# Differential scores in two pairs of PSUM banks at the end of each attention

## The chip, the cores and the metric

One Trainium2 chip, all 8 cores. Every core runs the same program on its own 2 of 16 sequences; there is no traffic between cores. The metric is the device time of one execution in microseconds, that of the slowest core.

## What is computed

One hybrid decoder layer on x of shape (16, 2048, 1024), float32, cut here to its frame:

```python
x = x + 0.5 * swiglu(rmsnorm(x, ffn1_norm), ffn1_gate, ffn1_up, ffn1_down)      # D_FF = 2816
h = rmsnorm(x, mix_norm); p = h @ w_in                 # diff q,k,v and dilated q,k,v; rope on q and k
# A: 4 differential heads, causal over all 2048 keys, v of 128 dims
s = einsum('bqhcd,bkhcd->bhcqk', q, k) * 64 ** -0.5    # c = 0, 1: two score maps for each head
attn = softmax(mask(s))[:, :, 0] - lam * softmax(mask(s))[:, :, 1]
a = rmsnorm(attn @ v, subln_gain) * (1 - lambda_init)
# B: 8 dilated sliding-window heads of 64 dims, branches (128,1), (512,4), (2048,16), merged by denominators
x = x + concat(a, b) @ w_out
x = x + 0.5 * swiglu(rmsnorm(x, ffn2_norm), ffn2_gate, ffn2_up, ffn2_down)
y = rmsnorm(x, final_norm)
```

## The kernel before

Each core runs five stages one after the other: FFN 1 of sequence 0 over all 2048 tokens; attention of sequence 0, with FFN 1 of sequence 1 as side work between its instructions; out-projection of sequence 0; attention of sequence 1, with FFN 2 of sequence 0 as side work; out-projection of sequence 1 and its FFN 2. All engines run lists written out ahead, each instruction with its semaphore waits.

**Slots.** `make_slots` makes a list of 257 slots per sequence; each engine goes through the same list in order. A slot may hold a batch `b` (the scores and exponentials of one block of keys), the value matmuls `avs` of earlier batches (two slots later, `LAG`), an item (a projection of the next unit), steps of a tile (`dpart`, `dnorm`, `dln`, `dhb`, `tt`), and side work: `side_a` and `side_b`, and squares, norms and turns. Units 0 to 3 are the dilated heads, two per unit, units 4 to 7 the differential heads. A unit of the latter has four tiles t of 512 queries with 4t + 4 blocks m of 128 keys each; so the last tile of unit 7 has m = 0 to 15, slots 232 to 247. For m = 12 to 15 only 512, 384, 256 and 128 queries are left (`c0`) and a causal mask is applied.

**Side work.** `make_side` lays the side FFN (gate, up, down and turn steps) over slots 12 to 236: `place_side` gives each slot as much as its due time asks, and the step of 3180 ns per slot that comes out is the smallest, in steps of 10, with which all of it fits. The last, down step 31, lands in slot 236 in both sequences. So slots 237 to 247 have no side matmuls. Sequence 0 has turns of h in slots 237 to 240 there (`pe_mixer_turn`, bank 7), sequence 1 the squares and scales of the last side output rows (VectorE line 2131, ScalarE line 1604).

**Banks.** PSUM has eight banks, `pb[0]` to `pb[7]`. Scores: banks 0 and 1, one per map. Side work: gate in 2, up in 3, down and turn in both. Values: 4 to 6. Items and turns: 7. The out-projection uses 0 to 3. `c2` and `c3` hold who wrote banks 2 and 3 last; `pe_side_bank` waits until that output has been read (for a down step: until VectorE's `dve_y`, line 2099).

**A differential batch.** PE (`pe_scores`, line 1256) waits until ScalarE has done the exponential of the batch before, then does two matmuls (line 1269), into banks 0 and 1. ScalarE (`act_exp`, line 1741) reads both banks with one instruction and writes P to one of four slots of PT. VectorE masks the diagonal blocks (`dve_mask`, line 1980). PE does the value matmuls (`pe_values`, line 1316), 8 for a full batch.

**The end of a tile.** After its last values VectorE copies and normalizes (lines 2027 to 2055), GpSimd takes the root (1046, 1049), VectorE scales to `hbt` (2062), PE turns it (`pe_tile_turn`, 1357), VectorE writes it to the mixed output (2068). For the last tile of unit 7 the turn stands in slot 255, behind the first 28 matmuls of the out-projection (`pe_out_begin`, line 1369); the rest of the out-projection waits for it. The turn of the tile before it stands in slot 241. The out-projection's sums are added to x by VectorE (2178); the x tiles for this come by DMA from x_mid (SP's queue: line 872 in sequence 1, issued behind the stores of line 858, in the order 4, 5, 6, 0, 1, 2, 3, 7 to 15; lines 759 and 747 in sequence 0).

Of the kernel before, what the change touches and what calls it, by code (L numbers as in the profile page):

```python
# [13 lines left out]
AF = mybir.ActivationFunctionType  # L14
# [55 lines left out]
def side_no(p, q, c):  # L70

    return 88 * p + 22 * q + c
# [37 lines left out]
class Batch:  # L110
# [3 lines left out]
    def __init__(self, n, seq, u, kind, t, diag=True, m=0, first=False, final=False):  # L114
        self.n, self.seq, self.u, self.kind, self.t = n, seq, u, kind, t
        self.diag, self.m, self.first, self.final = diag, m, first, final
        self.qs = range(1 if kind == "d1" and not diag and t == 0 else 0, 4)
        self.c0 = 128 * max(0, m - 4 * t)
        self.masked = kind != "df" or m >= 4 * t
        self.masks = 0  # L120
        self.tile = None

# [65 lines left out]
BATCHES, TILES = [], []  # L188
# [114 lines left out]
def side_order(p):  # L303

    out = []
    for q in range(4):
        for c in range(NCH):
            out += [("gate", q, c), ("up", q, c)]
            for g, grp in enumerate(GROUPS):
                if c == min(grp[-1] + 1, NCH - 1):  # L310
                    downs = [("down", q, 8 * g + k) for k in range(8)]
                    if g == NG - 1 and q < 3:
                        t = 4 * q + 4
                        downs = [("turn", q + 1, t), ("turn", q + 1, t + 1)] + downs[:4] + [("turn", q + 1, t + 2)] + \
                            downs[4:6] + [("turn", q + 1, t + 3)] + downs[6:]
                    out += downs
    return out
# [34 lines left out]
def make_side(p, mine):  # L352

    order = side_order(p)
    step = 2500
    while True:
        where = place_side(mine, order, step)
        if where is not None:
            break
        step += 10  # L360
    tn = 2 if p == 0 else 4
    if p == 0:
        for t in range(4):
            mine[2 + t].square.append((tn, t))
        mine[5].hb, mine[6].hb, mine[10].hb = [(tn, 0)], [(tn, 1)], [(tn, 2), (tn, 3)]
        mine[10].side_b, mine[11].side_b = [("turn", 0, 0), ("turn", 0, 1)], [("turn", 0, 2), ("turn", 0, 3)]
    for q in range(3):
        t = 4 * q + 4
        for k, c in enumerate((12, 13, 17, 18)):
            mine[where["up", q, c]].square.append((tn, t + k))  # L370
        for k, c in enumerate((12, 13)):
            mine[where["up", q, c] + 2].hb.append((tn, t + k))
        for k in range(2):
            mine[where["turn", q + 1, t + k]].hb.append((tn, t + 2 + k))
    freed = []
    for a in order:
        i = where[a]
        if a[0] == "up" and (a[1], a[2]) < (3, NCH - 3):
            mine[i].gate_up.append(side_no(p, a[1], a[2]) + 3)
        if a[0] == "up":  # L380
            mine[i].down += freed[:2]
            del freed[:2]
        if a[0] == "down" and a[2] % 8 == 7:
            freed += [side_no(p, a[1], c) + 6 for c in GROUPS[a[2] // 8] if (a[1], c) < (3, NCH - 6)]
    for j in range(8):
        mine[UNIT7 + 4 + 3 * j].w_out.append(j)
    if p == 0:
        at = 0
        for t in range(NT):
            sq = UNIT7 + 2 + 3 * t // 2 if t < 12 else where["down", 3, 24 + 2 * (t - 12) + 1] + 1  # L390
            at = max(at + 1, sq + 2)
            mine[sq].square.append((3, t))
            mine[at].hb.append((3, t))
            mine[at + 1].turn.append((3, t))
    else:
        for t in range(NT):
            i = where["down", t // 4, 24 + 2 * (t % 4) + 1]
            mine[i + 1].fsquare.append(t)
            mine[i + 3].fscale.append(t)
# [3 lines left out]
for p_ in range(NSEQ):  # L403
    make_side(p_, SLOTS[p_])
# [29 lines left out]
def end_of(seq, u):  # L434

    return seq * NB + sum(len(unit_batches(seq, v)) for v in range(u + 1))


def build_nc():
# [90 lines left out]
    PT = U16[:, 34816:38912].rearrange("p (s h t) -> p s h t", s=4, h=2)  # L530
# [27 lines left out]
    pall = es.enter_context(nc.psum_tensor("pall", [128, 8, 512], F32))  # L558
    pb = [pall[:, i, :] for i in range(8)]
# [12 lines left out]
    def sem(name):  # L572
        return es.enter_context(nc.semaphore(name))
# [29 lines left out]
    act_lam, act_sin, act_pj, act_e = sem("act_lam"), sem("act_sin"), sem("act_pj"), sem("act_e")  # L603
# [649 lines left out]
            e.wait_ge(dve_t2, it.r - 1)  # L1253
        e.matmul(pb[rot_bank(it)], lhsT=perm[:], rhs=qraw[:, it.r % 2, :], start=True, stop=True).then_inc(pe_rot, 1)

    def pe_scores(e, b):
        Q, K = QK[b.u % 2][:, 0, :], QK[b.u % 2][:, 1, :]
        if b.n >= 1:
            e.wait_ge(act_e, b.n)
        if b.n == end_of(b.seq, b.u) - len(unit_batches(b.seq, b.u)):  # L1260
            e.wait_ge(pool_add, b.seq * 64 + 8 * (b.u + 1))
            if b.u == 0:

                e.wait_ge(act_pj, b.seq * 96 + 12)
        if b.kind == "df":
            w = 512 - b.c0
            for c in range(2):
                ps = slice(64 * c, 64 * c + 64)
                ins = e.matmul(pb[c][:, 0:w], lhsT=K[ps, b.m * 128:(b.m + 1) * 128],  # L1269
                               rhs=Q[ps, b.t * 512 + b.c0:(b.t + 1) * 512], start=True, stop=True)  # L1270
        else:
            for q in b.qs:
                for h in range(2):
                    ps = slice(64 * h, 64 * h + 64)
                    if b.kind == "d16":
                        r = 4 * b.t + q
                        kv, qv = K[ps, r:r + 2033:16], Q[ps, r * 128:(r + 1) * 128]
                    elif b.kind == "d4":
                        k0 = 512 * (b.t - (not b.diag)) + q
                        kv, qv = K[ps, k0:k0 + 509:4], resid4(Q[ps, :], b.t, q)  # L1280
                    else:
                        k0 = 128 * (4 * b.t + q - (not b.diag))
                        kv, qv = K[ps, k0:k0 + 128], natural(Q[ps, :], 4 * b.t + q, 128)
                    ins = e.matmul(pb[h][:, q * 128:(q + 1) * 128], lhsT=kv, rhs=qv, start=True, stop=True)  # L1284
        ins.then_inc(pe_s, 1)
# [108 lines left out]
    def pe_side_bank(e, user):  # L1394

        kind, n = user["kind"], user["n"]
        if kind == "gate":
            e.wait_ge(dve_tg, n + 1)
        elif kind == "up":
            e.wait_ge(dve_aT, NIT + n + 1)  # L1400
        elif kind == "down":
            e.wait_ge(dve_y, n + 1)
        else:
            e.wait_ge(act_hT, n + 1)
# [70 lines left out]
    def pe_attention(e, seq):  # L1475
        c7 = {"tt": 16 * seq, "item": 0, "turn": 0}
        c2, c3 = {"kind": "turn", "n": NT - 2}, {"kind": "turn", "n": NT - 1}
        for s in SLOTS[seq]:
            b = s.b
            if b is not None:  # L1480
                pe_scores(e, b)
            if s.tt is not None and s.tt.u == 7 and s.tt.t == 3:
                pe_out_begin(e, seq, c2, c3)
            for a in s.side_a:
                pe_side(e, seq, a, c2, c3)
            for _, t in s.turn:
                pe_mixer_turn(e, t, c7)
            if s.after_turn:
                for b in s.avs:
                    pe_values(e, b)  # L1490
            if s.begin is not None:
                pe_item(e, s.begin, c7, 0)
            if s.item is not None:
                pe_item(e, s.item, c7, s.part)
                if s.item.u > 0:
                    c7["item"] = s.item.n + 1
                elif seq == 0 and s.item.k < 2:
                    pe_turn(e, 1, NT - 2 + s.item.k)
            if s.rot is not None and s.rot.u == 0:
                pe_rotate(e, s.rot)  # L1500
            if not s.after_turn:
                for b in s.avs:
                    pe_values(e, b)
            if s.tt is not None:
                pe_tile_turn(e, s.tt, c7)
            for a in s.side_b:
                pe_side(e, seq, a, c2, c3)
# [228 lines left out]
    def act_exp(e, b):  # L1736
        lo, hi = (0, 512 - b.c0) if b.kind == "df" else (128 * b.qs[0], 512)
        e.wait_ge(pe_s, b.n + 1)
        if b.n >= 4:
            e.wait_ge(pe_av, b.n - 3)  # L1740
        e.activation(out=PT[:, b.n % 4, :, lo:hi], in_=pall[:, 0:2, lo:hi], func=AF.Exp,  # L1741
                     scale=0.125).then_inc(act_e, 1)

    def act_tile_x(e, b):
# [562 lines left out]
```

## Time and profile before

| what | value |
|---|---|
| time, median of 3 runs | 2865.76 us (2864.77 to 3244.54) |
| profiled execution | 2865.51 us, span of its slowest core (core 7) 2864.0 us |
| spans of the cores | 2851.3 to 2864.0 us |
| mean granted TensorE clock of the cores | 0.992 to 0.996 |
| PE, VectorE, ScalarE, GpSimd busy | 97%, 55%, 36%, 30% of the span |

The span runs from the first to the last instruction of one core; the time has a microsecond or two around it. Busy PE is matmuls with modelled ends that overlap. Times in rows are microseconds from the start of core 7's span; of its sequences the first ends its attention near 1404, the second near 2331.

### The profile page before, as it was taken

Reading aid. Unit: us, or ns where it says so; the run is one execution under the profiler, and the core shown is the slowest. Engines: PE = TensorE matmul, PEld = TensorE weight load, DVE = VectorE, ACT = ScalarE, POOL = GpSimd, SP = SyncE. Lnnn points to the kernel's source line nnn. Section 1 sums busy time; section 2 is a strip of 40 time slices with the busy share of each in tenths; the row PEclk is TensorE's granted clock in tenths of the full one; section 3 lists DMA queues with packets and bytes.
Section 4 is the critical chain, followed back from the end, with each engine's and each line's share of the span. In section 5 each row is a group of like instructions: output and inputs, shape, how many; then the busy total and the mean of one; then the engine's idle time right before and its main releaser. Section 6 shows DMA issues by size and latency. Waiting matters only on the chain.

```text
span 2864.0 us, 56054 instructions; the slowest of 8 cores (2851.3 to 2864.0 us)
## 1 busy us (share of the span) xinstructions
PE 2765.1 (97%) x18464; PEld 1364.0 (48%) x18464; DVE 1579.3 (55%) x2467; ACT 1040.1 (36%) x1529; POOL 859.9 (30%) x1230
## 2 busy tenths in 40 slices
PE   6999999999999999998899999999999989999998
PEld 3444444455544545454445554454545444444444
DVE  4356425578776455545546878646464554224326
ACT  4111115544444434435424444344443345111114
POOL 0010010545445353534224554343443310010010
PEclk9999999999999999999999999999999999999999
DMA  8364064565566565665372445345424560011012
GB/s 211 81 119 106 19 133 142 148 132 138 140 166 155 125 175 132 190 165 175 122 229 80 132 117 179 93 125 164 127 95 160 140 203 1 30 67 38 8 60 118
DMA packets 139109, 353.74 MB, mean 124 GB/s; under 512 B 38960, under 2 KB 46768, under 8 KB 137520
## 3 DMA queue, kind: packets, MB, share of 16 engines
q0 software_dynamic: 68352, 207.14, 29.6%
q1 hardware_dynamic: 41040, 126.73, 13.1%
q10 hardware_dynamic: 29440, 16.27, 2.1%
q8 instruction: 161, 2.64, 0.4%
q14 instruction: 116, 0.95, 0.1%
HBM read 335.38 MB, written 79.69 MB: 145 GB/s over the span
## 4 chain that ended last, share of the span: by engine, by line
PE 86%; DVE 4%; issue 3%; DMA 3%; ACT 2%; POOL 1%; ACTq 0%; DVEq 0%; SPq 0%; POOLq 0%
PE pall L1438 10%; PE pall L1152 10%; PE pall L1160 10%; PE pall L1413 10%; PE pall L1422 10%; PE pall L1175 9%; PE pall L1232 7%; PE pall L1237 4%; PE pall L1369 4%; PE pall L1316 4%; PE pall L1269 3%; PE pall L1334 2%; PE pall L1284 2%; DMA x_sb<-w_mid 1%; PE pall L1345 1%
## 5 line engine op out<-in xcount | busy, mean ns | idle before, releaser
L1741 ACT ACTIVATE U<-pall 128x1024 bf16<-128x1024 f32 (+1 forms) x472 | 440.6, 933 | 420.9 <-PE pall L1269 319.8
L1852 DVE TENSOR_TENSOR U<-U,pall 128x512 bf16<-128x512 f32 x176 | 121.0, 688 | 433.6 <-PE pall L1160 423.0
L1657 ACT ACTIVATE U<-pall 128x512 f32<-128x512 f32 x176 | 105.1, 597 | 689.4 <-PE pall L1152 689.4
L1438 PE MATMUL pall<-x_sb 128*128 128x512 bf16 x1408 | 343.7, 380 | 11.5 <-ACT x_sb L1622 6.3
L1413 PE MATMUL pall<-x_sb 128*128 128x512 bf16 x1408 | 336.7, 382 | 6.3 <-DMA x_sb<-w_mid 6.1
L1152 PE MATMUL pall<-hT,U 128*128 128x512 bf16 x1408 | 335.8, 382 | 5.7 <-DVE hT L1831 5.7
L1422 PE MATMUL pall<-x_sb 128*128 128x512 bf16 x1408 | 334.2, 380 | 0.0
L1160 PE MATMUL pall<-hT,U 128*128 128x512 bf16 x1408 | 332.9, 379 | 0.0
L984 POOL TENSOR_TENSOR U<-U 128x512 bf16<-128x512 f32 x128 | 195.4, 1529 | 402.9 <-DVE U L1959 318.2
L1175 PE MATMUL pall<-U 128*128 128x512 bf16 x1408 | 307.3, 379 | 0.0
L2074 DVE SCALAR_TENSOR_TENSOR x_sb<-x_sb,pall 128x512 f32<-128x512 f32 x176 | 120.6, 685 | 286.5 <-ACT x_sb L1613 286.2
L2099 DVE SCALAR_TENSOR_TENSOR x_sb<-pall,x_sb 128x512 f32<-128x512 f32 x256 | 174.1, 685 | 156.9 <-PE pall L1438 154.8
L1232 PE MATMUL pall<-hT,U 128*128 128x512 bf16 x1024 | 247.6, 381 | 1.6 <-DVE x_sb L2178 1.1
L1843 DVE SCALAR_TENSOR_TENSOR x_sb<-pall,x_sb 128x512 f32<-128x512 f32 x256 | 175.7, 690 | 99.9 <-PE pall L1175 90.9
L1152 PEld LDWEIGHTS pall<-hT,U 128*128 128x128 bf16 x1408 | 137.9, 98 | 172.1 <-issue 9.7
L1160 PEld LDWEIGHTS pall<-hT,U 128*128 128x128 bf16 x1408 | 138.0, 98 | 166.8 <-issue 1.1
L1175 PEld LDWEIGHTS pall<-U 128*128 128x128 bf16 x1408 | 137.2, 98 | 163.1 <-issue 0.3
L972 POOL TENSOR_TENSOR U<-junk,U 128x512 f32<-128x512 bf16 x112 | 136.2, 1216 | 245.3 <-ACT junk L1683 239.2
L1413 PEld LDWEIGHTS pall<-x_sb 128*128 128x128 bf16 x1408 | 124.9, 98 | 158.7 <-issue 29.0
L1422 PEld LDWEIGHTS pall<-x_sb 128*128 128x128 bf16 x1408 | 124.2, 98 | 150.4 <-issue 19.3
L1438 PEld LDWEIGHTS pall<-x_sb 128*128 128x128 bf16 x1408 | 120.7, 97 | 156.5 <-issue 41.3
L2085 DVE TENSOR_TENSOR x_sb<-x_sb,pall 128x512 bf16<-128x512 f32 x176 | 120.4, 684 | 129.1 <-PE pall L1422 127.8
(133 smaller groups left out, 3436.4 us busy)
## 6 DMA issues: line engine op xcount, KB each, us to landing
x_sb<-w_mid POOLq DMA_DIRECT2D x528, 256.0 KB, 4.8
x_sb<-x_mid SPq DMA_DIRECT2D x53, 512.0 KB, 10.5
x_mid<-x_sb SPq DMA_DIRECT2D x44, 512.0 KB, 4.0
x_sb<-x SPq DMA_DIRECT2D x38, 512.0 KB, 7.8
w_mid<-U SPq DMA_DIRECT2D x66, 256.0 KB, 8.5
U<-w_mid POOLq DMA_DIRECT2D x66, 256.0 KB, 3.8
U<-w_in POOLq DMA_DIRECT2D x48, 256.0 KB, 4.5
U<-v_mid ACTq DMA_DIRECT2D x16, 512.0 KB, 5.4
```

The costliest lines, as they stand in the source:

```text
L972: e.tensor_tensor(out=t1b[:, k, :], in0=qraw[:, k, :], in1=CS[:, 0, tq * 512:(tq + 1) * 512], op=ALU.mult).then_inc(pool_t1, 1)
L984: e.tensor_tensor(out=rope_dst(it), in0=rope_src(t1b[:, k, :], it), in1=rope_src(t2b[:, k, :], it), op=ALU.add).then_inc(pool_add, 1)
L1152: ins = e.matmul(pb[k], lhsT=wg_r[:, c % NWG, dc, :], rhs=hT[:, dc, ts], start=dc == 0, stop=dc == 7)
L1160: ins = e.matmul(pb[2 + k], lhsT=wu_r[:, c % NWG, dc, :], rhs=hT[:, dc, ts], start=dc == 0, stop=dc == 7)
L1175: ins = e.matmul(pb[4 + yi % 4], lhsT=aT[:, cc % 8, b * 128:(b + 1) * 128], rhs=wd_r[:, cc % 6, dh * 512:(dh + 1) * 512], start=cc == grp[ ...
L1232: ins = e.matmul(bank, lhsT=w[:, dc, :], rhs=hT[:, dc, tq * 512:(tq + 1) * 512], start=dc == 0, stop=dc == 7)
L1413: ins = e.matmul(pb[2], lhsT=wgq[:, n % 3, dc, :], rhs=hTq[:, dc, :], start=dc == 0, stop=dc == 7)
L1422: ins = e.matmul(pb[3], lhsT=wuq[:, n % 3, dc, :], rhs=hTq[:, dc, :], start=dc == 0, stop=dc == 7)
L1438: ins = e.matmul(pb[2 + k % 2], lhsT=aTq[:, n % 8, b * 128:(b + 1) * 128], rhs=wdq[:, n % 6, dh * 512:(dh + 1) * 512], start=c == grp[0], ...
L1741: e.activation(out=PT[:, b.n % 4, :, lo:hi], in_=pall[:, 0:2, lo:hi], func=AF.Exp, scale=0.125).then_inc(act_e, 1)
L1843: e.scalar_tensor_tensor(out=xs, in0=pb[4 + yi % 4], scalar=0.5, in1=xs, op0=ALU.mult, op1=ALU.add).then_inc(dve_y, 1)
L2099: e.scalar_tensor_tensor(out=xs, in0=pb[2 + k % 2], scalar=0.25, in1=xs, op0=ALU.mult, op1=ALU.add).then_inc(dve_y, 1)
```

## The change

Each batch gets a `bank`, 0 unless set. `make_side` sets it for the batches behind the last slot that holds side work: 2 on odd slots, 0 on even ones, so slots 237, 239, ... 247 use banks 2 and 3, slots 238, 240, ... 246 banks 0 and 1. `pe_scores` waits for the exponential before the previous one where the bank differs from that of the batch before, and for banks 2 and 3 also for the last side outputs in them; the matmuls and the exponential take their bank from the batch. 11 batches per sequence change, 22 in all.

```diff
@@ class Batch, __init__
         self.masked = kind != "df" or m >= 4 * t
+
+        self.bank = 0
         self.masks = 0
@@ make_side
             freed += [side_no(p, a[1], c) + 6 for c in GROUPS[a[2] // 8] if (a[1], c) < (3, NCH - 6)]
+    for i, s in enumerate(mine):
+        if i > max(where.values()) and s.b is not None:
+            s.b.bank = 2 * (i % 2)
     for j in range(8):
@@ pe_scores
-    def pe_scores(e, b):
+    def pe_scores(e, b, c2, c3):
         Q, K = QK[b.u % 2][:, 0, :], QK[b.u % 2][:, 1, :]
-        if b.n >= 1:
+        before = BATCHES[b.n - 1] if b.n >= 1 else None
+        if before is not None and before.seq == b.seq and before.bank != b.bank:
+            e.wait_ge(act_e, b.n - 1)
+            if b.bank == 2:
+                pe_side_bank(e, c2)
+                pe_side_bank(e, c3)
+        elif before is not None:
             e.wait_ge(act_e, b.n)
...
-                ins = e.matmul(pb[c][:, 0:w], lhsT=K[ps, b.m * 128:(b.m + 1) * 128],
+                ins = e.matmul(pb[b.bank + c][:, 0:w], lhsT=K[ps, b.m * 128:(b.m + 1) * 128],
                                rhs=Q[ps, b.t * 512 + b.c0:(b.t + 1) * 512], start=True, stop=True)
@@ pe_attention
-                pe_scores(e, b)
+                pe_scores(e, b, c2, c3)
@@ act_exp
-        e.activation(out=PT[:, b.n % 4, :, lo:hi], in_=pall[:, 0:2, lo:hi], func=AF.Exp,
+        e.activation(out=PT[:, b.n % 4, :, lo:hi], in_=pall[:, b.bank:b.bank + 2, lo:hi], func=AF.Exp,
                      scale=0.125).then_inc(act_e, 1)
```

The order of instructions is the same on every engine; what differs is a wait. On PE, the end of slot 236 and slot 237 of the first sequence before (1438 is a side down step, 1316 values, 1269 scores, 1448 a turn of h):

```order
L1438 MATMUL pall<-x_sb 128x512 [waits dve_y]
L1438 MATMUL pall<-x_sb 128x512 x5
L1316 MATMUL pall<-U 128x129 [waits act_e]
L1316 MATMUL pall<-U 128x129 x7
L1269 MATMUL pall<-U 128x512 [waits act_e]
L1269 MATMUL pall<-U 128x512
L1448 MATMUL pall<-ident,x_sb 128x128 [waits act_pj,dve_tt,act_hT,dve_hb]
```

And after, where lines 1449, 1327, 1280 and 1459 are the same four:

```order
L1449 MATMUL pall<-x_sb 128x512 [waits dve_y]
L1449 MATMUL pall<-x_sb 128x512 x5
L1327 MATMUL pall<-U 128x129 [waits act_e]
L1327 MATMUL pall<-U 128x129 x7
L1280 MATMUL pall<-U 128x512 [waits act_e,dve_y]
L1280 MATMUL pall<-U 128x512
L1459 MATMUL pall<-ident,x_sb 128x128 [waits act_pj,dve_tt,act_hT,dve_hb]
```

The score stands where it stood; it gained the wait for `dve_y`, and its wait for `act_e` (the names are without their counts) asks for one exponential fewer. The same holds for every second score up to slot 247; those between have the lower count alone.

## Rows read from the trace of the kernel before

**Rows 1.** The page: the chain by engine, and the costliest group of ScalarE.
```profile
PE 86%; DVE 4%; issue 3%; DMA 3%; ACT 2%; POOL 1%; ACTq 0%; DVEq 0%; SPq 0%; POOLq 0%
...
L1741 ACT ACTIVATE U<-pall 128x1024 bf16<-128x1024 f32 (+1 forms) x472 | 440.6, 933 | 420.9 <-PE pall L1269 319.8
```
**Rows 2.** Line 1269, whole span: what PE sat idle for before it (us, times).
```profile
  ACT U L1741: 9.4, 14
```
**Rows 3.** Timeline, second tail: start us, us, engine, line, operation, [idle before <-releaser].
```profile
2324.14 0.39 PE L1269 MATMUL pall<-U 64*128 64x512 bf16 x2 [0.76 <-ACT U L1741]
...
2324.68 1.02 ACT L1741 ACTIVATE U<-pall 128x1024 bf16<-128x1024 f32 x1 [0.69 <-PE pall L1269]
```
**Rows 4.** Timeline, first tail, slots 240 and 241.
```profile
1391.21 1.02 ACT L1741 ACTIVATE U<-pall 128x1024 bf16<-128x1024 f32 x1 [0.46 <-PE pall L1269]
...
1392.13 1.01 ACT L1622 COPY hT<-pall 128x1024 bf16<-128x1024 bf16 x1
...
1392.48 0.39 PE L1269 MATMUL pall<-U 64*128 64x512 bf16 x2
...
1392.81 0.63 PE L1316 MATMUL pall<-U 128*128 128x129 bf16 x8
1393.03 1.03 ACT L1741 ACTIVATE U<-pall 128x1024 bf16<-128x1024 f32 x1
...
1393.28 0.38 PE L1357 MATMUL pall<-ident,hbt 128*128 128x128 bf16 x4
```
**Rows 5.** Timeline, first tail, from the exponential of m = 12 to the out-projection.
```profile
1398.17 1.02 ACT L1741 ACTIVATE U<-pall 128x1024 bf16<-128x1024 f32 x1 [0.69 <-PE pall L1269]
...
1402.83 0.29 DVE L1980 TENSOR_TENSOR U<-U,maskb 128x256 bf16<-128x256 bf16 x1 [0.62 <-ACT U L1741]
...
1403.27 0.27 PE L1316 MATMUL pall<-U 128*128 128x129 bf16 x2 [0.40 <-DVE U L1980]
...
1403.93 6.20 PE L1369 MATMUL pall<-U 128*128 128x512 bf16 x28 [0.38 <-issue]
```
**Rows 6.** Timeline, second tail, slots 236 to 241.
```profile
2311.36 0.69 DVE L2099 SCALAR_TENSOR_TENSOR x_sb<-pall,x_sb 128x512 f32<-128x512 f32 x1 [1.03 <-PE pall L1438]
...
2312.11 1.02 ACT L1741 ACTIVATE U<-pall 128x1024 bf16<-128x1024 f32 x1
...
2313.03 1.05 ACT L1604 ACTIVATE junkq<-x_sb 128x1024 bf16<-128x1024 f32 x1
...
2316.87 0.69 DVE L2062 TENSOR_TENSOR hbt<-hb,sz 128x512 bf16<-128x512 f32 x1 [1.05 <-POOL sz L1049]
...
2318.79 0.61 PE L1269 MATMUL pall<-U 64*128 64x512 bf16 x2 [0.34 <-ACT U L1741]
...
2320.17 0.54 PE L1357 MATMUL pall<-ident,hbt 128*128 128x128 bf16 x4
```
**Rows 7.** Timeline, end of the second attention: out-projection, then the last tile's hbt and turn.
```profile
2330.69 7.89 PE L1369 MATMUL pall<-U 128*128 128x512 bf16 x28 [0.34 <-issue]
...
2337.61 0.69 DVE L2062 TENSOR_TENSOR hbt<-o_b,sz 128x512 bf16<-128x512 f32 x1 [1.70 <-POOL sz L1049]
...
2338.67 0.38 PE L1357 MATMUL pall<-ident,hbt 128*128 128x128 bf16 x4
```
**Rows 8.** Line 872, the x loads of sequence 1; timeline, the first use of them.
```profile
L872 SPq DMA_DIRECT2D x_sb<-x_mid x16: 340/516/2089, 2320.5 to 2332.6; - x16
...
DMA to landing us min/median/max: 6.1/13.5/26.4
...
2340.34 2.48 DVE L2178 TENSOR_TENSOR x_sb<-pall,x_sb 128x512 f32<-128x512 f32 x4 [0.70 <-PE pall L1369]
```
**Rows 9.** Window of the first tail: busy us by engine, PEclk, DMA share, GB/s.
```profile
1386.00:1392.00 6.00, 5.60 (x46) 4.27 (x44) 3.09 (x3) 5.21 (x7) 1.61 (x2) 0.50 0.92 282
```
**Rows 10.** Timeline, second out-projection, two blocks of 16 matmuls.
```profile
2347.36 5.30 PE L1369 MATMUL pall<-U 128*128 128x512 bf16 x16
...
2352.95 3.62 PE L1369 MATMUL pall<-U 128*128 128x512 bf16 x16
```

## The prediction

> **What bounds the kernel now.** I read the page first, then what waits around the score matmuls, then the timeline of the two stretches that the change touches, then the granted clock there. PE holds 86% of the chain that ended last, so the 420.9 us that ScalarE idles before the exponentials [rows 1] are mostly cover, not loss: almost everywhere side matmuls of the FFN stand between two scores. The one place without them is the end of each attention: the 11 batches after the last slot with side work (slots 237 to 247: keys m = 5 to 15 of the last tile of unit 7), once per sequence; I call it the tail. In the whole kernel PE waited 9.4 us at a score for an exponential, in 14 places [rows 2], and nearly all lie in the tails. In the timeline the reader is to see a loop [rows 3]: score, 0.54 us to the start of the exponential, 1.02 us of it, 0.15 us to the next score. That is 1.71 us for each batch, of which ScalarE works 1.02 and idles 0.69, waiting for the score.
>
> **The change part by part.** No instruction is added, removed or moved; only the banks and waits of 22 batches change. Before, score n waits for exponential n-1; now for n-2, and where it goes to banks 2 and 3 also for VectorE to have read the last side outputs out of them.
>
> *The new period.* With two pairs of banks score n+1 is computed under exponential n, so ScalarE sets the pace if PE is quicker. Instructions of this size that stand back to back on ScalarE start 0.91 us apart though each lasts 1.02: exponential at 1391.21, copy at 1392.13, exponential at 1393.03 [rows 4]; I take 0.92. PE needs 0.33 us from score to values and 0.47 us for the 8 value matmuls (1392.48, 1392.81, 1393.28) [rows 4], 0.80 in all. The wait through one pair of banks asks for 1.02 + 0.15 + 0.54 = 1.71 us per two batches, 0.86 each. So the pace is 0.92 us instead of 1.71: 0.79 us less for each full batch that nothing else holds. By the Trainium skill (ScalarE: Activation LUTs, What ACT_TABLE_LOAD costs) an activation with constant scale and bias lasts 186 ns plus 0.833 ns an element and neighbours overlap by some 93 ns, an estimate of 0.95 us for 1024 elements. The rows show 0.91 to 0.92; by the page's figures the gain would be about 0.3 us smaller.
>
> *First sequence.* Slots 237 to 240 still carry the turns of h, each of which waits for VectorE and ScalarE. Score m = 9 at 1392.48 stands just behind values and turns, so its exponential (1393.03) does not move. Then comes the turn of the tile (1393.28, some 0.25 us on PE), then score 10 at about 1393.5, no longer waiting: exponential 10 at 1394.05, 11 at 1394.97, 12 at 1395.89, against 1398.17 before [rows 5]: 2.3 us.
>
> *The last batches.* The values of m = 12 to 15 wait for a mask of VectorE (0.29 us) and stand ahead of later scores. Counted from the start T of exponential 12 the out-projection came at T + 5.76 before (1398.17 to 1403.93 [rows 5]). After: mask 12 is done and values 12 start at T + 1.02 + 0.11 + 0.29 + 0.15 = T + 1.57; their 8 matmuls end at T + 2.02; then score 15, its exponential at T + 2.41 (0.38 long), its mask, its values at T + 3.34 and the out-projection 0.66 later (1403.27 to 1403.93 [rows 5]), T + 4.00. That is 1.76 us less; here the masks, not the banks, end last. First sequence: 2.3 + 1.75 = 4.05 us.
>
> *Second sequence.* Score 5 is the first on banks 2 and 3 and now waits for VectorE's read of the last down output, which ends at 2311.36 + 0.69 = 2312.05 [rows 6]: score at 2312.20, exponential at 2312.74 where it was 2312.11, 0.6 us late. Only values 3 and score 6 are queued behind it on PE, so that is the whole price. (In the first sequence the same lateness lies under the wait for the turns.) Behind exponential 5 stands a square (1.05 us long [rows 6]; 0.92 to its start, 1.04 to the next), so exponential 6 is at 2314.70, 7 at 2315.62, 8 at 2316.54, 9 at 2317.46. The turn of the tile waits for hbt, whose chain over VectorE and GpSimd does not move and ends at 2316.87 + 0.69 = 2317.56 [rows 6]. Where PE waits for hbt at the end, it starts 0.37 us after it (2338.30 to 2338.67 [rows 7]). So the turn is at 2317.93, score 10 at 2318.2, exponential 10 at 2318.75, 11 at 2319.67, 12 at 2320.59; before, 12 stood at 2324.68 [rows 3] and the out-projection at 2330.69 [rows 7]. Now it comes at 2320.59 + 4.00 = 2324.6: 6.1 us.
>
> *What is late next.* Behind the scores the path is not PE: the last tile goes over VectorE, GpSimd and VectorE (hbt 2337.61) to PE (2338.67) [rows 7], beside 28 out-projection matmuls that are done by then. This chain moves with its start at its old length, so I count the gains in full. The cover that thins is DMA. In the second sequence 16 loads of x are issued from 2320.5 on whatever the change does, the shortest 6.1 us to landing, the median 13.5 [rows 8]. At about 282 GB/s [rows 9] each takes 1.86 us; the tile of block 0 is the fourth, that of block 1 the fifth: 2332.2 and 2334.0. VectorE asks at 2340.34 - 6.1 = 2334.2 [rows 8] and 1.2 us later. So 8 us of margin become 2, and GpSimd's FFN weight loads, which come behind that same tile's root, start 6 us earlier too: at worst block 1 is 1 to 2 us late. I take nothing. From there on PE sets the pace to the end, and all cores have the same tails.
>
> Sum: 4.05 + 6.1 = 10.2 us. The profiled execution took 2865.5 us (span 2864.0), the median is 2865.8. 2865.5 - 10.2 = 2855.3, from the median 2855.6; I give 2855.5. About 2% (57 us) is what a measurement tells from no change; this is 0.36%.
>
> **The rivals.**
> *A. The clock falls in the tail.* The granted clock was 0.50 in 1386 to 1392 [rows 9], and score to tile turn at 1.2 GHz took 1.38 us (2318.79 to 2320.17 [rows 6]). At that level PE would set 1.38 us a batch instead of ScalarE 0.92. From m = 8 or 9 to the end that leaves 1.2 us of gain in the first sequence and 2.6 in the second: 2865.5 - 3.8 = 2861.7. Against it: PE now idles less between scores (0.80 busy of 0.92 us, not of 1.71). The Trainium skill (TensorE: Matmul & The Clock Gate, A second HAM failure mode: psum-queue depth-cycling) speaks for it: a kernel that cycles its PSUM banks each iteration idles briefly between groups of matmuls, and its clock swings between the levels. By that rule 2861.7 would hold. The trace has such swings already with one pair of banks, at a lower density, so I keep it a minority.
> *B. The clock gains.* A denser tail may save low stretches behind it: 16 matmuls took 5.30 us at 2347.36 and 3.62 at 2352.95 [rows 10]. Two such stretches are 3 us more: 2852.3.
> *C. Late x tiles* take up to 2 us of the second gain: 2857.5.
> *D. Slower.* The second out-projection falls to 1.2 GHz for long, because its start is moved against whatever sets the clock. Price 1.68 us for each 16 matmuls [rows 10]; from 6 blocks of 16 on (10.2 / 1.68) the gain is gone, with 8 blocks (13.4) it ends at 2868.7. Before, one block was so, and PE has no gap there; little speaks for it.
> *E. Nothing comes of it,* since turns and masks hold the whole tail: 2865. Against it, PE's waits in m = 10 to 12 name the exponential alone.
>
> **How the numbers follow.** Forecast 0.74 (its own range 2853 to 2858), A 0.11, B 0.06, C 0.05, D 0.02, E 0.02. The range reaches toward A and B: 2851.5 to 2861. Nearly all cases lie within 2%: faster 0.01, same 0.98, slower 0.01.
>
> **What would show it.** In the new profile: exponentials 0.92 us apart for m = 6 to 9 and 10 to 12 of the second sequence and 10 to 12 of the first, with no idle time of ScalarE before them; the first score on banks 2 and 3 behind VectorE's down read, 0.6 us late; 4.0 us from exponential 12 to the out-projection; PE's wait for exponentials down from 9.4 us to under 3. It is wrong if starts are 1.4 us apart at a clock of 0.50 (A), if VectorE waits for a DMA at the first out blocks (C), or if the tails are shorter by 10 us and the end is not.

## The result and the profile after

The changed kernel takes 2857.05 us (median of 8 runs) against 2865.74 us for the kernel before (8 runs). The ratio is 0.9963, with a 95% interval of 0.9952 to 0.9975: 10.6 us less (7.2 to 13.8). The ratio leaves out disturbed executions, such as the slowest of each kernel, 3080 and 3245 us. The profiled execution took 2854.78 us; its cores have spans of 2838.1 to 2853.2 us, mean 2847.0, against a mean of 2857.3 before, 10.3 us less.

In this kernel lines are 5 further down ahead of `pe_scores` (GpSimd's root at 1054, the x loads at 877) and 11 behind it: 1280 are the scores, 1327 the values, 1368 the turn of a tile, 1380 the out-projection, 1449 side down steps, 1752 the exponential, 2110 VectorE's read of a side down output. The page, the chain by engine and the group that answers to [rows 1]:

```profile
PE 86%; DVE 4%; issue 3%; DMA 3%; ACT 2%; POOL 1%; ACTq 0%; DVEq 0%; SPq 0%; POOLq 0%
...
L1752 ACT ACTIVATE U<-pall 128x1024 bf16<-128x1024 f32 (+1 forms) x472 | 439.8, 934 | 412.0 <-PE pall L1280 312.1
```

At this scale nothing is to be seen: the shares are the same, and ScalarE's idle time before exponentials fell by 8.9 us out of 420.9. The view of line 1280, what PE sat idle for before a score (us, times), shows the change, against 9.4 us in 14 places [rows 2]:

```profile
  DVE x_sb L2110: 1.1, 2
  ACT U L1752: 0.8, 1
```

The old wait is all but gone. The new wait for the side outputs stands in its place twice, once per sequence, 0.57 us each. Where it went is seen in the timeline of the second tail, core 1 (start us, us, engine, line, operation, [idle before <-releaser]):

```profile
2308.30 0.69 DVE L2110 SCALAR_TENSOR_TENSOR x_sb<-pall,x_sb 128x512 f32<-128x512 f32 x1 [1.03 <-PE pall L1449]
...
2309.14 0.39 PE L1280 MATMUL pall<-U 64*128 64x512 bf16 x2 [0.57 <-DVE x_sb L2110]
...
2309.68 1.02 ACT L1752 ACTIVATE U<-pall 128x1024 bf16<-128x1024 f32 x1 [0.75 <-PE pall L1280]
...
2310.60 1.05 ACT L1615 ACTIVATE junkq<-x_sb 128x1024 bf16<-128x1024 f32 x1
...
2311.64 3.85 ACT L1752 ACTIVATE U<-pall 128x1024 bf16<-128x1024 f32 x4
...
2313.81 0.69 DVE L2073 TENSOR_TENSOR hbt<-hb,sz 128x512 bf16<-128x512 f32 x1 [1.04 <-POOL sz L1054]
...
2314.86 0.38 PE L1368 MATMUL pall<-ident,hbt 128*128 128x128 bf16 x4
2315.18 0.39 PE L1280 MATMUL pall<-U 64*128 64x512 bf16 x2
...
2315.73 4.16 ACT L1752 ACTIVATE U<-pall 128x1024 bf16<-128x1024 f32 x5 [0.23 <-PE pall L1280]
...
2320.06 0.38 ACT L1752 ACTIVATE U<-pall 128x256 bf16<-128x256 f32 x1 [0.17 <-PE pall L1280]
...
2320.99 0.27 PE L1327 MATMUL pall<-U 128*128 128x129 bf16 x2 [0.17 <-DVE U L1991]
...
2321.70 6.20 PE L1380 MATMUL pall<-U 128*128 128x512 bf16 x28 [0.45 <-issue]
```

Here the reader is to see rows "x4" and "x5" of exponentials, drawn together because ScalarE no longer idles between them, where every one stood alone with 0.69 us of idle time before [rows 3]. The starts within them are 0.90 to 0.92 us apart, except 1.02 between exponentials 8 and 9. The one gap left, at 2315.73, is the turn of the tile behind hbt.

**A number for each core.** From each core's timeline I read the length of a tail: from the start of VectorE's last read of a down output (2308.30 above) to the first matmul of the out-projection (2321.70; so 13.40 us). In the profile of before, core 7's second tail is 2311.36 [rows 6] to 2330.69 [rows 7], 19.33 us. "Clock at 1.2 GHz" is the sum of the stretches in which a core's granted clock was at the lower level, over its whole record; about 2 us of it lie behind the last instruction (35.2 is 33.1 us within the span for the kernel before, 25.2 is 23.0 for the changed one). Means of the 8 cores of the profiled executions, all kernels of the study in one table (times in us; the ratio is to the kernel before, run on the same chip, with its interval):

| kernel | first tail | second tail | clock at 1.2 GHz, whole record | ratio |
|---|---|---|---|---|
| before | 23.03 | 19.43 | 35.2 | 1 |
| after | 19.58 | 13.45 | 25.2 | 0.9963 (0.9952 to 0.9975) |
| a1_first_only | 19.47 | 19.42 | 36.9 | 0.9990 (0.9980 to 0.9999) |
| a2_second_only | 23.51 | 13.42 | 29.6 | 0.9973 (0.9962 to 0.9984) |
| b1_late | 20.15 | 15.98 | 29.7 | 0.9975 (0.9962 to 0.9989) |
| a4_swap | 19.40 | 13.59 | 25.3 | 0.9960 (0.9945 to 0.9975) |
| d1_one_wait | 19.25 | 13.42 | 24.9 | 0.9963 (0.9946 to 0.9979) |
| d2_old_one | 23.43 | 20.01 | 34.2 | 1.0000 (0.9989 to 1.0011) |
| a3_old_waits | 24.54 | 21.73 | 49.4 | 1.0012 (1.0002 to 1.0022) |
| d3_two_more_waits | 25.02 | 21.99 | 48.7 | 1.0011 (0.9999 to 1.0023) |
| c1_fill_old | 16.99 | 12.33 | 35.8 | 0.9985 (0.9972 to 0.9997) |
| c3_fill | 15.59 | 9.78 | 28.0 | 0.9969 (0.9954 to 0.9984) |
| b2_long_old | 48.23 | 38.03 | 66.0 | 1.0094 (1.0073 to 1.0116) |
| b3_long_new | 38.86 | 25.15 | 42.0 | 1.0027 (1.0017 to 1.0037) |

The last four have tails of another number of batches. Between before and after the tails lost 3.45 + 5.98 = 9.4 us of the 10.3 that the mean span lost.

### The profile page after: what moved, and what is told of

Same layout as the page of the kernel before. It is cut to its first block, busy times and chain, and to the rows that moved or that the text cites. A ratio compares the mean times of both kernels' runs of the same rounds, so it can differ in the third digit from the quotient of the medians.

```text
span 2853.2 us, 56078 instructions; the slowest of 8 cores (2838.1 to 2853.2 us)
## 1 busy us (share of the span) xinstructions
PE 2759.0 (97%) x18464; PEld 1360.5 (48%) x18464; DVE 1578.1 (55%) x2467; ACT 1039.5 (36%) x1529; POOL 859.9 (30%) x1230
## 4 chain that ended last, share of the span: by engine, by line
PE 86%; DVE 4%; issue 3%; DMA 3%; ACT 2%; POOL 1%; ACTq 0%; DVEq 0%; SPq 0%; POOLq 0%
PE pall L1449 10%; PE pall L1157 10%; PE pall L1165 10%; PE pall L1424 10%; PE pall L1180 9%; PE pall L1433 9%; PE pall L1237 6%; PE pall L1242 4%; PE pall L1327 4%; PE pall L1380 3%; PE pall L1280 3%; DMA x_sb<-w_mid 2%; PE pall L1345 2%; PE pall L1295 2%; PE pall L1356 1%
```

## The experiments

### Is the gain in the tails, and does it add up?

The change in the first sequence alone, and in the second alone:

```diff
-        if i > max(where.values()) and s.b is not None:
+        if p == 0 and i > max(where.values()) and s.b is not None:     # a1_first_only
+        if p == 1 and i > max(where.values()) and s.b is not None:     # a2_second_only
```

> Only the first sequence's tail alternates banks. I measure each tail from the start of VectorE's last down read to the first out-projection matmul (mean over 8 cores: 23.0 and 19.4 us before, 19.6 and 13.45 with the whole change). Theory P (ScalarE's pace sets the tails and their gain reaches the end one for one): tails 19.6 and 19.4, time 3 to 4 us under before. Theory K (a good part of the 10 us comes from less time at the low TensorE clock elsewhere, of which the change had 25 us per core against 35): tails the same, but the time does not follow them, near 0 or near -7. Theory S (only the second tail counts, as the first gain is used up by the stage behind it): time as before.

> Only the second sequence's tail alternates banks. Theory P: tails 23.0 and 13.45 us, time 6 us under before, and the gains of the two halves add up to the 10 us of the whole. Theory K: the sum of the two halves misses the whole by more than 3 us. Rival C (late x tiles): VectorE waits at the first out-projection sums, gain 4 us or less.

Measured: 0.9990, or 2.9 us (0.3 to 5.7), and 0.9973, or 7.7 us (4.6 to 10.9), together the 10.6 of the whole. Each interval is about 3 us wide to either side, so that they add up to the last digit is luck; the mean spans lost 3.0 and 7.0 us. In each only the tail of its own sequence is shorter, by 3.6 and 6.0 us; the other is within half a microsecond of before. The halves add up within what can be measured, and by the tails the second is worth 1.7 times the first. Theory K is out by the sum. Theory S, no gain from the first sequence, is out by the mean span, 3.0 us less, and by the time only just (0.3 us).

### Do all batches gain alike?

The alternation begins five slots later, so that six of eleven batches keep banks 0 and 1:

```diff
-        if i > max(where.values()) and s.b is not None:
+        if i > 241 and s.b is not None:
```

> The changed kernel, alternating only behind slot 241, so that the first six of the eleven batches go on with banks 0 and 1, and the last five (all with narrower matmuls, or in the diagonal part of the last tile) alternate. Theory: the five keep their short periods (0.92, 0.90, 0.96, 0.78, 0.77, and 4.2 us from the last exponential to the output projection instead of 5.8), and the others go back to 1.7; the second sequence's stretch is about 19.4 - 0.7 x 4 - 1.6 = 15.0 us, the first's about 23.0 - 4.4 = 18.6 to 20.5, since its start is bound by the turn of the tile and not by the banks; time about 2858.5, ratio 0.9975. Rival (most of the gain comes at the start of the stretch, where the full width scores are): ratio 0.999.

Measured: 0.9975; tails of 20.15 and 15.98 us. The first lies within what was expected, the second is 1 us above 15.0: its periods on banks 0 and 1 are 1.71 us, and 1.93 on cores where the clock is at 1.2 GHz. The five late batches alone give 2.9 and 3.5 us; the six early ones give the other 0.6 in the first sequence, where turns of h bind, and 2.5 in the second, where the turn of the tile and the late first score take their part. The time was 0.8 us from the forecast, the rival's 0.999 is just outside the interval.

### Does it grow with the number of batches?

Both kernels with the side work ending eleven slots earlier, so 22 batches behind it:

```diff
-SIDE_FIRST, SIDE_LAST = 12, 236
+SIDE_FIRST, SIDE_LAST = 12, 225      # b2_long_old from before, b3_long_new from after
```

> The kernel before, with the side work ending eleven slots sooner (SIDE_LAST 225 instead of 236), so that the stretch behind it has about 22 batches instead of 11. It is the base for the run with the new banks. By either theory the batches behind the side work keep the old period of 1.71 us (1.9 where a clock at 1.2 GHz meets them), so the stretch has about 38 to 42 us instead of 19.4 and 23.0. The whole: 2855 to 2885, since the same side work is packed more tightly ahead of it.

> The changed kernel with the same SIDE_LAST 225, so about 22 batches alternate between the bank pairs instead of 11. Theory (the gain is one exponential's path less for each batch, 1.71 to 0.9, save at the turns of tiles): against the run with the old banks and the same SIDE_LAST, eleven more batches give up to 11 x 0.8 = 8.8 us for each sequence, less 1 to 2 us for one more turn of a tile, so the two stretches together shrink by 9.4 + 14 to 17 = 23 to 27 us, and the ratio of the two times is 0.9905 to 0.992. Rival (the gain is the clock that stays high in the last eleven batches, or something that comes once for each sequence): about 10 us as with eleven batches, ratio 0.9965.

Measured on one chip: 2892.96 and 2871.81 us, 21.2 us apart by these medians and 19.2 by their ratios to the kernel before, where 23 to 27 were expected and the rival said 10. With 4 and 10 runs the time is the weaker witness here; the tails say more. The base came out above its forecast (2892.96 against at most 2885), and its first tail at 48.2 us above the 38 to 42: its first eight periods, up to 4.6 us long, hold the turns of h. The tails shrank by 9.4 and 12.9 us, 22.3 together, against 9.4 us with eleven batches each. The second tail's loop, b3_long_new, core 5, timeline of PE:

```profile
2325.42 0.39 PE L1280 MATMUL pall<-U 64*128 64x512 bf16 x2
2325.75 0.63 PE L1327 MATMUL pall<-U 128*128 128x129 bf16 x8
2326.30 0.39 PE L1280 MATMUL pall<-U 64*128 64x512 bf16 x2
2326.63 0.63 PE L1327 MATMUL pall<-U 128*128 128x129 bf16 x8
2327.19 0.39 PE L1280 MATMUL pall<-U 64*128 64x512 bf16 x2
...
2328.51 0.39 PE L1280 MATMUL pall<-U 64*128 64x512 bf16 x2 [0.38 <-ACT U L1752]
```

Scores follow each other after 0.88 us, with values between them and no idle time; every few batches PE has caught up and waits for an exponential (2327.19 to 2328.51). So the gain comes with each batch and not once for each sequence. It is 0.8 us (1.71 to some 0.92) only where nothing else holds the batch: the 22 more batches gave 12.9 us, 0.59 each, as the eight periods under the turns of h gain nothing and a second turn of a tile takes its part. Some of the 22.3 us is the clock: in the two tails together b2_long_old has 41 us at 1.2 GHz and b3_long_new 19.

### Is it the banks or the wait?

Banks alternate, but the score still waits for the exponential just before it, as in the old kernel:

```diff
-            e.wait_ge(act_e, b.n - 1)
+            e.wait_ge(act_e, b.n)
```

> The banks alternate in both tails as in the change, but each score waits for the exponential just before it, as it did. This takes the concurrency away and keeps the cycling of banks. Theory P: starts of exponentials 1.71 us apart again, tails 23.0 and 19.4 + 0.0 to 0.6 us (the wait for VectorE at the first score), time as before. Theory Q (the gain comes from the other banks themselves, for instance from less conflict between PE's writes and ScalarE's reads): exponentials nearer, gain of several us kept. Theory of the clock page (cycling banks makes the clock swing): more time at the low clock than before in the tails, time a few us above before.

Measured: 1.0012, above 1 by a hair, tails 1.5 and 2.3 us longer than before. Without the lower count nothing is gained, as it should be. That it costs, with 24 us at 1.2 GHz in the two tails for 11, is what the third theory of the expectation forecast, that cycling through banks makes the clock swing. The runs behind it show another cause. The timeline of its second tail, core 6, shows where:

```profile
2322.03 0.39 PE L1280 MATMUL pall<-U 64*128 64x512 bf16 x2 [0.76 <-ACT U L1752]
...
2322.57 1.02 ACT L1752 ACTIVATE U<-pall 128x1024 bf16<-128x1024 f32 x1 [0.69 <-PE pall L1280]
2323.95 0.39 PE L1280 MATMUL pall<-U 64*128 64x512 bf16 x2 [0.97 <-ACT U L1752]
...
2324.50 1.02 ACT L1752 ACTIVATE U<-pall 128x1024 bf16<-128x1024 f32 x1 [0.90 <-PE pall L1280]
```

Batches alternate between the old period and one 0.21 us longer (0.90 of idle time instead of 0.69), at matmuls of 0.39 us in both, so it is not the clock. The long ones are those that go to banks 2 and 3. Two things set these apart: the banks, and two more waits on `dve_y`, long fulfilled, that stand behind the wait for the exponential. Three kernels part them. d1_one_wait is the changed kernel with these waits only at the first score on banks 2 and 3 of a tail, the one that needs them. d2_old_one is a3_old_waits with the same edit. d3_two_more_waits is the kernel before, all on banks 0 and 1, with two fulfilled waits added at every score of a tail from its second on:

```diff
-            if b.bank == 2:
+            if b.bank == 2 and BATCHES[b.n - 2].bank == 0:     # d1_one_wait; d2_old_one has it and act_e, b.n
@@ d3_two_more_waits, from the kernel before: banks 0 and 1 only, b.more from the second score of a tail on
             e.wait_ge(act_e, b.n)
+            if b.more:
+                pe_side_bank(e, c2)
+                pe_side_bank(e, c3)
```

> The change, with the waits for VectorE's last down reads only at the first score on banks 2 and 3 (they were repeated, long fulfilled, at five later ones per sequence, two waits each). Theory R (a fulfilled wait that stands behind the wait for an exponential costs PE about 0.1 us): the gaps that read 1.02 and, in the last batches, 0.96 and 0.78 us get shorter by 0.1 to 0.2 where PE is late and stay where ScalarE is, tails 0.1 to 0.4 us shorter than with the change (19.6 and 13.45). Theory N (fulfilled waits are free): tails as with the change. Time as with the change within the noise.

> Alternating banks, each score waits for the exponential just before it, and the waits for VectorE's reads only at the first score on banks 2 and 3. The run with the repeated waits had gaps of 1.71 and 1.92 to 2.18 us in turn, tails 24.5 and 21.7 us, 3 us over before. Theory R: gaps 1.71 throughout at the full clock, tails 23.0 to 23.6 and 19.4 plus up to 0.6 us, time as before. Rival (cycling of the banks costs it): gaps and tails as in that run.

> The kernel before, banks 0 and 1 throughout, with two fulfilled waits for VectorE added to each tail score but the first. The price by itself. Theory R: gaps 1.92 us at the full clock for 1.71, tails about 1.5 to 2 us longer than before (23.0 and 19.4) and more where the clock falls, time 3 to 6 us over before. Rival (bank cycling): gaps 1.71, time as before.

Measured: d2_old_one 1.0000, with the alternation of banks and the old wait. The period is 1.71 us again (1.93 on cores where the clock is at 1.2 GHz, as in the kernel before), for batches on either pair of banks; core 5:

```profile
2312.14 1.02 ACT L1752 ACTIVATE U<-pall 128x1024 bf16<-128x1024 f32 x1 [0.69 <-PE pall L1280]
...
2313.31 0.39 PE L1280 MATMUL pall<-U 64*128 64x512 bf16 x2 [0.76 <-ACT U L1752]
...
2313.85 1.02 ACT L1752 ACTIVATE U<-pall 128x1024 bf16<-128x1024 f32 x1 [0.69 <-PE pall L1280]
```

d3_two_more_waits has one pair of banks and the long period at every batch; core 2, its score and exponential (lines 1284 and 1756 there):

```profile
2317.50 0.39 PE L1284 MATMUL pall<-U 64*128 64x512 bf16 x2 [0.97 <-ACT U L1756]
...
2318.05 1.02 ACT L1756 ACTIVATE U<-pall 128x1024 bf16<-128x1024 f32 x1 [0.90 <-PE pall L1284]
2319.43 0.39 PE L1284 MATMUL pall<-U 64*128 64x512 bf16 x2 [0.97 <-ACT U L1756]
...
2319.97 1.02 ACT L1756 ACTIVATE U<-pall 128x1024 bf16<-128x1024 f32 x1 [0.90 <-PE pall L1284]
```

So the cost is that of the waits: 0.21 us for two that are already fulfilled, where a score starts as soon as its last release lets it. The alternation itself costs nothing that can be seen. In the changed kernel the same waits stand, yet d1_one_wait, without them, is no faster (0.9963 both; tails 0.3 and 0.03 us shorter, and the 0.3 comes from the gap between exponentials 7 and 8 of the first tail, told of below). There is little room, though. The loop through the pair 2 and 3 is 1.02 + 0.15 + 0.21 + 0.54 = 1.92 us for two batches, 0.96 each, just above ScalarE's 0.91, where it is 0.86 without the waits. Eleven batches hardly show it: in the second tail the exponentials of m = 8 and 9 moved together, from 1.02 to 0.90 us, and the turn of the tile took it back at the next, 1.26 to 1.37; the last three gaps changed and kept their sum (2.51 and 2.50). The longer tails of b3_long_new do show it: full exponentials stand 0.92 and 1.00 us apart in turn there. A kernel with such a long tail and one wait was not run.

### Does it matter which pair comes first?

```diff
-            s.b.bank = 2 * (i % 2)
+            s.b.bank = 2 * ((i + 1) % 2)
```

> The parity is swapped: the first batch of each tail stays on banks 0 and 1, so that no score has to wait for VectorE's last down read. Theory P: exponential 5 of the second tail 0.6 us earlier and the tile's turn, which waits for hbt, holds exponential 10 where it was, so the 0.6 us is used up by that wait: second tail 13.4 to 13.5 us as with the change, gap from exponential 9 to 10 about 1.8 us instead of 1.26. Rival: the 0.6 us goes through, second tail 12.85. First tail 19.6 in both. Time as with the change, -10 us, within the noise.

Measured: 0.9960, with tails of 19.40 and 13.59 us. The first score of the second tail no longer waits for VectorE, 0.6 us sooner; the gap that hbt sets is 1.9 us instead of 1.26, and takes it all back. The rows of the tile turn, a4_swap, core 5:

```profile
2311.66 0.69 DVE L2073 TENSOR_TENSOR hbt<-hb,sz 128x512 bf16<-128x512 f32 x1 [1.05 <-POOL sz L1054]
...
2312.74 0.38 PE L1368 MATMUL pall<-ident,hbt 128*128 128x128 bf16 x4 [0.68 <-DVE hbt L2073]
```

PE waits at the turn here, where in the changed kernel it came to it with no idle time. The order of the pairs makes no difference to the time.

### The other remedy

PE's idle time can also be filled with side work. Its last slot is 240 instead of 236, with the old banks (c1_fill_old), and with the new ones and one wait (c3_fill):

```diff
-SIDE_FIRST, SIDE_LAST = 12, 236
+SIDE_FIRST, SIDE_LAST = 12, 240
```

> The kernel before with the side work spread to slot 240 instead of 236, and the old banks: the other way to fill PE's idle time between the scores. Seven batches are left without side work instead of eleven. Theory (each batch without side matmuls loses about 0.7 us of PE's time): four fewer give 4 x 0.7 x 2 = 5.6 us, ratio 0.998, and the changed banks on top of it (the run with side work to slot 240 and the new banks had 0.9969) are worth only the rest, 3 us. Rival (the shorter stretch has the same waits at its start and end, and the turns of the tile and of h, which now stand ahead of it, gain nothing): ratio 1.0, and the banks are worth 9 us here too.

> d1 with side work spread four slots further (to slot 240, step 3140 ns instead of 3180), so that each tail has 7 batches instead of 11. Theory P: PE idles only 0.1 us per batch in the new tails, so four batches less are worth 0.5 us per sequence; in the second sequence the square and the wait for the tile's turn go under side work too, 1 us more; in the first the turns of h now wait at the end of the tail, where no side work covers them: nothing or a loss of 1 to 2 us. In sum -1 to +1 us against the change. Rival (idle PE in the tails is still worth several us): 3 us or more under the change.

Measured: 0.9985 and 0.9969. Filling alone gives 4.3 us (0.9 to 8.0); the 5.6 expected lie within it. The two remedies treat the same idle time: with seven batches left the banks add 4.6 us instead of 10.6 (tails 1.4 and 2.6 us shorter), and both together are no better than the banks alone (0.9969 and 0.9963, where -1 to +1 us was expected between them). The expectation for the banks here was 3 us, the rival's 9; the tails, 4.0 us shorter together, speak against the rival, while the times alone could not tell. These two ran on different chips, each against its own base. No kernel of the study beats the changed one by more than its interval.

## Why the prediction was right, and where it was off

**The bound and the sum.** The bound held: in the tails the round trip between score and exponential set the pace, and now ScalarE does, save at the turns and masks. The forecast was 2855.5 us and 10.2 us of gain; measured were 2857.05 and 10.6 (7.2 to 13.8) by the ratio. That these two gains are so near is in part luck. The tails gave 3.45 + 5.98 = 9.4 us, 0.7 less than the forecast for them, and 0.9 us came from outside the tails, where none was forecast.

**The new period.** Right: 0.92 and 0.90 us between full exponentials, no idle time of ScalarE that the rows show, with 1.02 once in a tail for the fulfilled waits. Its term for PE was too small: 0.80 us a batch forecast, 0.88 measured. The 0.47 us for eight value matmuls was read between values and the turn of a tile [rows 4]; between values and a score they take 0.55 to 0.56 (2326.63 to 2327.19 in b3_long_new). ScalarE's 0.92 hides the difference. By the figures of the Trainium skill (ScalarE: Activation LUTs, What ACT_TABLE_LOAD costs) the period would be an estimated 0.95; the trace has 0.90 to 0.92.

**The second sequence.** Right nearly row by row. The first score waits until 0.15 us after the down read (2308.30 + 0.69 to 2309.14), its exponential is 1.38 us behind the read's start, as worked out; the next exponential comes 1.96 us later, as worked out; hbt ends at 2314.50 and the turn starts 0.36 us behind it (forecast 0.37); from exponential 5 to exponential 12 it is 7.87 us (forecast 7.85). The forecast gain was 6.1, measured 5.98.

**From exponential 12 to the out-projection.** T + 4.15 instead of T + 4.00, with T = 2315.73 + 0.92 + 0.90 = 2317.55: exponential 15 at T + 2.51 for 2.41, its values at T + 3.44 for 3.34, the out-projection 0.71 behind them for 0.66. The masks do end last there (the values at 2320.99 wait for line 1991), but PE comes 0.10 us late to score 15. I had let the eight values ahead of it take 0.45 us; they took 0.56 (2319.12 to 2319.68), the term just named. In d1_one_wait, without the fulfilled waits, it is 0.55, so it is not these.

**The first sequence.** This term was mis-sized: 4.05 forecast, 3.45 measured. The mechanism stands. From exponential 9 to 12 the mean of the cores fell from 5.14 to 2.93 us (2.2 gained, 2.3 forecast), and from exponential 12 to the out-projection from 5.88 to 4.21 (1.7 gained, 1.76 forecast). The missing 0.4 us lie ahead of exponential 9, where the forecast let nothing move. Between exponentials 7 and 8 a core needs 1.8 to 2.3 us or, where a stretch at 1.2 GHz lies over the turns of h, 2.8 to 2.9. In the profile of before one core had the long case, number 7, on whose rows the sum was made. After, 5 of 8 did, and the mean of this gap rose from 2.08 to 2.52 us. Core 2 of the changed kernel (exponentials 7 and 8 with the copies of the turned h around them), and the granted clock of three windows there (us, PE, PEld, DVE, ACT, POOL busy, then PEclk):

```profile
1377.36 1.02 ACT L1752 ACTIVATE U<-pall 128x1024 bf16<-128x1024 f32 x1
1378.75 1.01 ACT L1633 COPY hT<-pall 128x1024 bf16<-128x1024 bf16 x1 [0.36 <-PE pall L1459]
1380.22 1.02 ACT L1752 ACTIVATE U<-pall 128x1024 bf16<-128x1024 f32 x1 [0.46 <-PE pall L1280]
```

```profile
1374.00:1377.60 3.60, 2.62 (x20) 1.74 (x18) 1.89 (x2) 3.60 (x6) 2.36 (x3) 0.52 0.96 312
1377.60:1381.40 3.80, 3.75 (x34) 3.09 (x34) 1.29 (x1) 2.98 (x4) 0.00 (x0) 0.55 1.03 374
1381.40:1389.00 7.60, 6.95 (x81) 4.40 (x78) 1.70 (x6) 6.24 (x8) 0.00 (x0) 1.00 0.99 302
```

Through the middle one ScalarE waits for PE twice, at a granted clock of 0.55; the alternating batches behind it run at 1.00. The long case does not follow the new banks: a1_first_only has it on 3 of 8 cores, a4_swap on 1 and d1_one_wait on none, but a2_second_only, whose first sequence is the old one, on 6, and d2_old_one on 4. So it is more likely chance, which one profile of each kernel can't settle. A forecast on the mean of the cores would not have had it either, as only one of them showed it; its place is in the range.

**The clock.** I left it as it was, with 11% on a loss (rival A) and 6% on a gain (B). It gained, in the second tail itself (6.7 us at 1.2 GHz before, none after), while the first tail had a little more, 5.6 us for 4.2. The second tail of core 7 before, and that of core 1 after, each with a window of the out-projection behind it:

```profile
2311.36:2330.69 19.33, 13.30 (x123) 8.54 (x121) 9.20 (x14) 11.54 (x15) 4.72 (x6) 0.82 0.69 220
2330.69:2397.00 66.31, 62.99 (x354) 30.68 (x355) 42.41 (x60) 35.51 (x70) 7.61 (x14) 0.95 0.45 151
```

```profile
2308.30:2321.70 13.40, 10.98 (x123) 6.84 (x121) 9.21 (x16) 10.99 (x15) 4.72 (x6) 1.00 0.50 182
2321.70:2388.00 66.30, 61.44 (x362) 30.69 (x363) 43.64 (x60) 37.11 (x74) 7.60 (x14) 1.00 0.54 179
```

PE is busy 69% of the old tail at a mean clock of 0.82, and 82% of the new at 1.00. In a2_second_only, a4_swap, d1_one_wait and c3_fill no core had any time at 1.2 GHz in its second tail either. In a1_first_only, whose second tail is the old one, it has 6.8 us at 1.2 GHz, and cores show the long gaps of 1.93 us again. So rival A did not come: on all cores the full exponentials of the second tail stand at most 1.02 us apart where no turn or square lies between them, and not 1.38, and those of the first tail from 10 to 12 are 0.90 to 0.92 apart. The rule that spoke for it (the Trainium skill, TensorE: Matmul & The Clock Gate, A second HAM failure mode: psum-queue depth-cycling) is not borne out by the cycling alone: d2_old_one cycles its banks with all else old, and has 34.2 us at 1.2 GHz against 35.2 and a ratio of 1.0000. The clock is the smaller part of the 5.98 us: core 1 of the kernel before had no time at 1.2 GHz in its second tail and needed 18.79 us, so 5.3 us are gained at the full clock, and about 0.6 come from the low stretches that are gone. The last 0.9 us of the 10.3 lie outside the tails. The second out-projection is 0.55 us shorter from its first to its last matmul, mean 66.52 us for 67.07, with 1 us less at 1.2 GHz; that this is the clock is argued, not shown. The rest is a stretch ahead of the first tail that is 1.3 us shorter and one between the tails that is 0.9 longer, where the change does nothing: the two profiled executions differ by as much by themselves.

**Late x tiles (C).** The loads of x landed in 6.5 us at least, 16.7 in the median, against 6.1 and 13.5 [rows 8], and came in time: in the changed kernel VectorE's waits between 2330 and 2345 name the matmuls and one ScalarE instruction, and no DMA:

```profile
DVE hb L1837 <- ACT rstd L1581: 2.5, 1, 2.5
DVE x_sb L2189 <- PE pall L1380: 2.4, 4, 1.0
DVE U L2079 <- PE pall L1368: 0.9, 1, 0.9
```

**The rest.** The price of 0.6 us for the late first score was right, and hidden in the first sequence as forecast. What I had not priced at all are the repeated fulfilled waits; they cost 0.12 us at one batch of the second tail, which the turn of the tile takes back.

## What to carry to other kernels

Where a stretch has no filler between a matmul and the activation that reads it, a second set of PSUM banks makes the round trip one of the slower engine's instructions; its worth is at most the number of such batches times the time that each can save (22 x 0.79 = 17 us here, of which turns, masks and the late first score left 9.4), and it is found by listing which waits of the matmul's line name the activation, not by the idle share of the activation's engine. Then look for what shares the stretch: a transposition that waits for a chain over other engines takes back whatever is won ahead of it, and filler work and double buffering pay for the same gap once. Work out such a sum on several cores, since one core's rows may carry a stretch at the lower clock that the others don't have, and leave room in the range for such stretches. Last, wait once for what needs one wait: a wait that is long fulfilled is not free where the matmul behind it is awaited.

## What the runs showed that was not expected

Two waits of PE that are already fulfilled, standing behind a wait that is not, delay the matmul by 0.21 us together (0.97 us of idle time for 0.76, in a3_old_waits and d3_two_more_waits, with the matmuls at 0.39 us). By this, 20 such scores in d3_two_more_waits make at most 4.2 us; against the kernel before, which has the same banks, its tails are 4.55 us longer and its time 3.2 us by the ratio of 1.0011, whose interval just reaches 1 (0.9999 to 1.0023). In a3_old_waits 12 scores have them, 2.5 us, and its tails are 2.8 us longer than those of d2_old_one, which differs from it in these waits alone. The tails of both kernels also hold more time at 1.2 GHz, so these sums fit the 0.21 us and don't measure it; the rows do.

With them goes the clock: in the two tails together these kernels have 24 to 25 us at 1.2 GHz, against 12 us in d2_old_one, 11 in the kernel before and 5.6 in the changed one. The runs fit a PE that sits longer at the lower clock when it idles a little longer in each loop, but none of them makes the idle time longer in another way than by more waits, so what ties the two stays open.
